# First token pair of a hybrid encoder layer on Trainium2: who squares x, who copies the transposes, and when the gates' small matrices are asked for

## The chip, the cores and the metric

One Trainium2 chip, 8 cores. Each core runs the same program on one of the eight sequences of the batch, without exchange between cores. The time of a run is the device time in microseconds (us) of the slowest core. Engines by their names in the profile: PE (TensorE, matrix products), DVE (VectorE), ACT (ScalarE), POOL (GpSimd), SP (SyncE, which here only issues transfers). Transfers run on 16 DMA engines that all queues of a core share.

## What is computed

One layer on x of shape (8, 4096, 1024) with float32 in and out. Cut to what matters here:

```python
mod = jax.nn.silu(c) @ w_ada + b_ada
shift, scale, gate = jnp.split(mod, 3, axis=-1)
h = rmsnorm(x, g_norm) * (1.0 + scale[:, None]) + shift[:, None]
z = h @ w_in
(pv, pg, q, k, v, gg, a_low, mg_pool, mg_gla) = jnp.split(z, SPLIT_POINTS, axis=-1)
pooled = causal_multiscale_pool(pv)
y_pool = einsum(pooled, w_pool_group) * pool_scale * silu(pg)
log_a = log_sigmoid(a_low @ w_alpha_up + b_alpha) / 16
o = rmsnorm(gla_chunked(q, k, v, log_a), g_gla_head)     # causal gated linear attention
y_gla = o * silu(gg)
merged = sigmoid(mg_pool) * (y_pool @ w_pool_out) + sigmoid(mg_gla) * (y_gla @ w_gla_out)
y = rmsnorm(x + gate[:, None] * (merged @ w_out), g_final)
```

## The kernel before

The 4096 tokens of a core are worked through in four **pairs** of 1024 tokens; a pair is two tiles (a = 0 and 1) of 512 tokens, and a tile is four rows of 128 tokens. One list, made by `all_stages`, sets the order of the work on every engine: each engine walks the whole list and does its own part of each entry, so two entries that stand one behind the other in the list stand so on each engine that has a part in both. An entry is (stage, pair, number). Semaphores, written out by hand, tie the engines together.

The first pair starts with nothing on the chip. Its entries are:

- `xs` s: row s of x has been loaded by SP (L898, all eight rows asked for at the start, straight after the small `cols`). ACT squares it and sums (L513), POOL makes 1/sqrt of the mean (L829, L831). In the first pair POOL then issues two transfers more from a list called `head` (L832, L833).
- `xm` s: DVE scales row s into `xn` in bf16 (L649).
- `xb` i: PE transposes 8 blocks of 128 x 128 into one PSUM bank (L393), four entries for tile 0 and four for tile 1; each waits for the four `xm` of its tile. In the first pair ACT copies the bank to `hT` (L517); in later pairs DVE does, with scale and shift in the same instruction (L657).
- `ada` j, `mod` j: eight times, PE multiplies silu(c) with a piece of w_ada (L400), DVE adds the biases (L661, L662) and applies scale and shift to block j of `hT` (L668). The first `mod` waits for all eight copies of transposes. Between them `vc` adds one block of the product with the first weight block v0 for seven rows at once (L379).
- `al` (a_low, L410, needs the matrix `wal`), `up` (the product with w_alpha_up, L417, needs the tile `w_up`), and the rest of v (L424, needs block v1 from its ninth row on); then q, k and all that follows (L368 is the line of most products).

**What feeds them.** POOL issues every transfer that casts float32 to bf16, and all of those are on one queue, which the profile calls q0. SP's transfers, plain ones, are on q1. Before, POOL issues at its start `wal` (L806: 128 partitions x 8 pieces of 16 numbers, that is 1024 small packets) and four copies of w_alpha_up into `w_up` (L808: 64 packets), and then a fixed sequence: three transfers of `head` at once (ada 0, ada 1, block v0), and two more behind the POOL part of each `xs`: ada 2 and 3, ada 4 and 5, ada 6 and 7, blocks v1 and q, block k and the pooling weights, block gg0. A piece of ada is 128 packets that write 512 KB (1 MB read), a block writes 1 MB (2 MB read), in 128 packets too; a row of x is 128 packets of 4 KB. SP's next transfers are four that repeat a vector on all partitions (L908 to L911, 128 packets each), when the last `mod` is done (L907).

Of the kernel before, what the change touches and what calls it, by code (L numbers as in the profile page):

```python
# [9 lines left out]
BF16 = mybir.dt.bfloat16  # L10
# [108 lines left out]

def all_stages():  # L120
    out = []
    for a in range(2):
        for s in range(4):
            out += [("xs", 0, 4 * a + s), ("xm", 0, 4 * a + s)]
        out += [("xb", 0, 4 * a + i) for i in range(4)]
    for j in range(8):
        out += [("ada", 0, j), ("mod", 0, j)] + ([("vc", 0, j - 1)] if j else [])
    out += [("vc", 0, 7)] + [("v", 0, i) for i in range(NACC)]
    rest = []
    for p in range(NP):  # L130
        f, qk = front(p)
        for n, g in enumerate(f):
            if n and rest:
                out += rest.pop(0)
            out += g
        out += qk + middle(p) + back(p)
        rest = [g for s in range(4, 8) for g in rows_out(p, s)] + [[("fs", p, 7), ("fy", p, 6)], [("fy", p, 7)]]
    for g in rest:
        out += g
    return out  # L140
# [32 lines left out]
def build_nc():  # L173
# [15 lines left out]
    wal_d = din("w_al", [128, 8, 16])  # L189
    wup_d = din("w_alpha_up", [16, 512])  # L190
# [26 lines left out]
    with ExitStack() as es:  # L217
# [29 lines left out]
        w_up = sb("w_up", [128, 512], BF16)  # L247
        wal = sb("wal", [128, 8, 32], BF16)
# [14 lines left out]
        hT = [sb(f"hT{a}", [128, 8, T], BF16) for a in range(2)]  # L263
# [43 lines left out]
        S = {n: es.enter_context(nc.semaphore(n)) for n in names}  # L307
# [28 lines left out]
        def bk(key, w=512):  # L336
            return PS[:, bank[key] * 512:bank[key] * 512 + w]
# [166 lines left out]
        def _(act):  # L504
# [3 lines left out]
            for key in order:  # L508
                st, p, i = key
                n = n_of(key)  # L510
                if st == "xs":
                    act.wait_ge(x_in[i], 16 * (p + 1))
                    act.activation(out=xn[i], in_=xt[i % 2] if p else x0[i], func=AF.Square, accum_out=xss[:, i:i + 1]).then_inc(S["x_sq"], 1)  # L513
                elif st == "xb" and p == 0:
                    a, kp = divmod(i, 4)
                    act.wait_ge(S["xb_ps"], n)
                    act.copy(out=hT[a][:, 2 * kp:2 * kp + 2, :], in_=bk(key).bitcast(BF16).rearrange("p (k t) -> p k t", k=2)).then_inc(S["xb_sb"], 1)  # L517
                elif st == "al":
                    act.wait_ge(S["al_ps"], n)
                    if p:  # L520
# [2 lines left out]
                elif st == "up":  # L523
                    a, h = divmod(i, 4)
# [3 lines left out]
                elif st == "ln":  # L528
                    a, h = divmod(i, 4)
# [7 lines left out]
                elif st in ("q", "k"):  # L537
                    a, h = divmod(i, 4)
# [18 lines left out]
                elif st == "gg":  # L557
                    j, a = divmod(i, 2)
# [19 lines left out]
                elif st == "mgp":  # L578
                    j, a = divmod(i, 2)
# [7 lines left out]
                elif st == "mgg":  # L587
                    j, a = divmod(i, 2)
# [31 lines left out]
        def _(dve):  # L620
# [22 lines left out]
            for key in order:  # L643
# [3 lines left out]
                if st == "xm":  # L647
                    dve.wait_ge(S["x_rs"], n)
                    dve.tensor_scalar(out=xn[i], in0=xt[i % 2] if p else x0[i], scalar1=xrs[:, i:i + 1], scalar2=None, op0=ALU.mult).then_inc(S["x_xn"], 1)  # L649
                elif st == "xb" and p:  # L650
                    a, kp = divmod(i, 4)
                    dve.wait_ge(S["xb_ps"], n)
                    dve.wait_ge(S["mgg_ps"], 16 * p)
# [137 lines left out]
        def _(pool):  # L791
# [10 lines left out]
            pool.wait_ge(S["pool_set"], 4)  # L802
            pool.tensor_copy(out=ident[:, :], in_=tif).then_inc(S["pool_set"], 1)
            pool.tensor_copy(out=trimask[:, :], in_=ttf).then_inc(S["pool_set"], 1)
            pool.wait_ge(S["dve_zero"], 2)
            pool.dma_start(out=wal[:, :, 0:16], in_=wal_d).then_inc(S["wal_in"], 16)  # L806
            for g in range(4):
                pool.dma_start(out=w_up[32 * g:32 * g + 16, :], in_=wup_d).then_inc(S["wup_in"], 16)  # L808
            pool.wait_ge(S["dve_set"], 1)
            head = [("ada", 0), ("ada", 1), seq[0]] + [("ada", j) for j in range(2, 8)] + [seq[n] for n in range(1, 4)] + [("wg", 0), seq[4]]  # L810

            def issue_head(n):
                for _q in range(n):
                    if head:
                        a, b = head.pop(0)
                        if a == "ada":
                            pool.dma_start(out=ada[b], in_=wa_d[b].rearrange("p (w k m) -> p w k m", w=2, k=8)).then_inc(ada_in[b], 16)
                        elif a == "wg":
                            pool.dma_start(out=wg, in_=wg_d.rearrange("p (g k n) -> p g k n", g=4, k=2)).then_inc(S["wg_in"], 16)
                        else:  # L820
                            cast(a, b)

            issue_head(3)
            for key in order:
                st, p, i = key
                n = n_of(key)
                if st == "xs":
                    pool.wait_ge(S["x_sq"], n)
                    pool.tensor_scalar(out=xrs[:, i:i + 1], in0=xss[:, i:i + 1], scalar1=1.0 / D, scalar2=EPS, op0=ALU.mult, op1=ALU.add).then_inc(S["x_var"], 1)  # L829
                    pool.wait_ge(S["x_var"], n)  # L830
                    pool.tensor_tensor(out=xrs[:, i:i + 1], in0=xrs[:, i:i + 1], in1=mhalf[:, 0:1], op=ALU.pow).then_inc(S["x_rs"], 1)  # L831
                    if p == 0:  # L832
                        issue_head(2)  # L833
                elif st == "hin":
                    j, a = divmod(i, 2)
                    pool.wait_ge(S["k_sb"], 8 * p + 8)
                    if i >= 4:
                        pool.wait_ge(S["pl"], n - 4)
                        if a:
                            pool.wait_ge(S["h_out"], 8 * p + j - 1)  # L840
                    if a:
                        pool.wait_ge(S["pv_sb"], n - 1)
                        pool.tensor_copy(out=pvh[i % 4][:, 0:16], in_=pvh[(i - 1) % 4][:, 512:528]).then_inc(S["h_in"], 1)
                    else:
                        if p:
                            pool.wait_ge(S["h_out"], 8 * (p - 1) + j + 1)
                        pool.tensor_copy(out=pvh[i % 4][:, 0:16], in_=hist[:, j, :]).then_inc(S["h_in"], 1)
                elif st == "win" and i % 2:
                    j = i // 2
                    pool.wait_ge(S["pv_sb"], n)  # L850
                    pool.wait_ge(S["h_in"], n - 1)
                    pool.tensor_copy(out=hist[:, j, :], in_=pvh[i % 4][:, 512:528]).then_inc(S["h_out"], 1)
                    if key in keeps:
                        pool.wait_ge(S["wsum"], scan_no[key] + 1)
                        pool.tensor_copy(out=lsum[:, j:j + 1], in_=wsum[scan_no[key] % 2][:, 511:512]).then_inc(S["l_out"], 1)
                elif st == "yp":
                    j, a = divmod(i, 2)
                    pool.wait_ge(S["pl"], n)
                    pool.wait_ge(S["pg_sb"], n)
                    if p:  # L860
                        pool.wait_ge(S["wgo_sb"], 16 * p)
                    pool.tensor_tensor(out=ypool[a][:, j, :], in0=pl[i % 3], in1=spg[i % 4], op=ALU.mult).then_inc(S["yp"], 1)  # L862
                elif st == "st":
                    pool.wait_ge(S["sq"], n)
                    if n > 2:
                        pool.wait_ge(S["on"], n - 2)
                    pool.tensor_scalar(out=rsq[:, i % 2, :], in0=ssq[:, i % 2, :], scalar1=1.0 / 256, scalar2=EPS, op0=ALU.mult, op1=ALU.add).then_inc(S["var"], 1)
                    pool.wait_ge(S["var"], n)
                    pool.tensor_tensor(out=rsq[:, i % 2, :], in0=rsq[:, i % 2, :], in1=mhalf[:, 0:4], op=ALU.pow).then_inc(S["rs"], 1)
                elif st == "wgo":  # L870
                    a, j = divmod(i, 8)
                    pool.wait_ge(S["wgo_sb"], n)
                    pool.wait_ge(S["wpo_sb"], 16 * p + 16)
                    pool.tensor_tensor(out=t1[a][:, j, :], in0=t1[a][:, j, :], in1=tmp[tmp_no[key] % 3][:, :], op=ALU.add).then_inc(S["mrg"], 1)  # L874
                elif st == "fs":
                    pool.wait_ge(S["f_sq"], n)
                    if n > 8:
                        pool.wait_ge(S["f_y"], n - 8)
                    pool.tensor_scalar(out=rsy[:, i:i + 1], in0=ssy[:, i:i + 1], scalar1=1.0 / D, scalar2=EPS, op0=ALU.mult, op1=ALU.add).then_inc(S["f_var"], 1)
                    pool.wait_ge(S["f_var"], n)  # L880
                    pool.tensor_tensor(out=rsy[:, i:i + 1], in0=rsy[:, i:i + 1], in1=mhalf[:, 0:1], op=ALU.pow).then_inc(S["f_rs"], 1)
                for nx in after.get(key, ()):
                    if loads[nx][0] == "cast":
                        pool.wait_ge(S[st + "_ps"], n)
                        if key in (("wo", 0, 14), ("wo", 0, 15)):
                            pool.wait_ge(wo_out[i % 2], 16)
                        cast(*nx)
# [116 lines left out]
```

## Time and profile before

| | us |
|---|---|
| median of 3 runs | 1271.28 (1271.06 to 1271.84) |
| profiled execution, its own time | 1270.67 |
| its span on the slowest core, core 6 | 1269.1 |
| PE busy | 1223.7 (96% of the span) |
| DVE, ACT, POOL busy | 607.8, 500.4, 353.9 |
| PE busy from 0 to 20 us | 2.22 |
| PE busy from 20 to 60 us | 25.82 |
| PE busy from 60 to 1265 us | 1195.68 |

The span runs from the first to the last instruction of the core. A row of the timeline gives start and length, then engine, line, written and read tiles; an idle time in brackets with its releaser. In a landing, the first time counts from the issue to the last byte's semaphore. Rows of the timeline merge instructions of one kind.

### The profile page before, as it was taken

What the parts mean: (1) busy time and instruction counts of PE and PEld (TensorE: products, weight loads), DVE (VectorE), ACT (ScalarE), POOL (GpSimd) and SP (SyncE); (2) the same over time, 40 slices, a digit from 0 to 9 for tenths busy, and PEclk for the clock granted to TensorE, in tenths of its full rate; (3) what the DMA queues carried; (4) which work ended last, traced back from release to release, by engine and by line L of the source; (5) the groups of instructions that cost most, each with busy time, mean ns of one, the idle gap of its engine ahead of it and who ended that gap; (6) DMA issues with size and microseconds to landing.
All of it is one profiled execution on the core that took longest, in us unless ns stands there. A gap on an engine that the chain in (4) does not pass through costs nothing.

```text
span 1269.1 us, 22089 instructions; the slowest of 8 cores (1266.0 to 1269.1 us)
## 1 busy us (share of the span) xinstructions
PE 1223.7 (96%) x6576; PEld 599.2 (47%) x6576; DVE 607.8 (48%) x992; ACT 500.4 (39%) x1062; POOL 353.9 (28%) x534
## 2 busy tenths in 40 slices
PE   1899999999999999999999999999999999999997
PEld 1445554454444455454444454545444445555443
DVE  3453565446573146362565226544357324635135
ACT  4162445342154445534035344544215444542402
POOL 6000344214420045221431015421342004521043
PEclk9999999999999999999999999999999999999999
DMA  9996822796379314752178633454237931383103
GB/s 207 169 169 108 185 36 67 152 197 147 78 189 219 84 34 68 147 136 84 34 174 178 179 67 67 76 142 117 67 72 188 217 73 34 68 183 67 67 1 133
DMA packets 29504, 148.47 MB, mean 117 GB/s; under 512 B 4368, under 2 KB 4560, under 8 KB 18384
## 3 DMA queue, kind: packets, MB, share of 16 engines
q0 software_dynamic: 12544, 78.22, 37.3%
q1 hardware_dynamic: 16848, 68.84, 16.1%
q8 instruction: 60, 0.98, 0.3%
q14 instruction: 52, 0.43, 0.1%
HBM read 204.29 MB, written 20.97 MB: 177 GB/s over the span
## 4 chain that ended last, share of the span: by engine, by line
PE 91%; DMA 4%; DVE 1%; POOL 1%; issue 1%; ACT 0%; POOLq 0%; DVEq 0%; ACTq 0%; SPq 0%
PE ps L368 66%; PE ps L465 9%; PE ps L424 8%; DMA yp<-w_ada 3%; PE ps L500 1%; PE ps L487 1%; PE ps L488 1%; PE ps L494 1%; DMA rw<-x 1%; PE ps L393 1%; POOL t L874 1%; PE ps L442 1%; PE ps L417 1%; PE ps L477 1%; PE ps L471 1%
## 5 line engine op out<-in xcount | busy, mean ns | idle before, releaser
L368 PE MATMUL ps<-hT,slot 128*128 128x512 bf16 x2944 | 652.7, 379 | 1.1 <-ACT t L586 0.9
L368 PEld LDWEIGHTS ps<-hT,slot 128*128 128x128 bf16 x2944 | 285.5, 98 | 329.1 <-issue 2.4
L797 POOL DMA_DIRECT2D slot<-w_blocks x70 | 43.1, 616 | 403.8 <-PE ps L368 285.7
L465 PE MATMUL ps<-slot,t 128*128 128x512 bf16 x512 | 119.8, 379 | 3.3 <-POOL t L874 3.3
L368 PE MATMUL ps<-sgg,slot 128*128 128x512 bf16 x512 | 117.7, 379 | 0.0
L368 PE MATMUL ps<-yp,slot 128*128 128x512 bf16 x512 | 113.9, 379 | 0.0
L424 PE MATMUL ps<-slot,hT 128*128 128x512 bf16 x456 | 104.9, 379 | 0.0
L874 POOL TENSOR_TENSOR t<-t,tmp 128x512 bf16<-128x512 bf16 x64 | 76.4, 1195 | 100.7 <-DVE tmp L773 100.7
L617 ACT ACTIVATE junkf<-yo 128x1024 bf16<-128x1024 f32 x27 | 28.4, 1052 | 141.4 <-DVE yo L785 141.4
L685 DVE TENSOR_TENSOR rqk<-ps,rw 128x512 bf16<-128x512 f32 x64 | 44.2, 691 | 82.8 <-PE ps L368 57.7
L752 DVE SCALAR_TENSOR_TENSOR G_f<-G_f,decay,ps 128x256 f32<-128x256 f32 x128 | 53.0, 477 | 61.3 <-PE ps L494 61.2
L465 PEld LDWEIGHTS ps<-slot,t 128*128 128x128 bf16 x512 | 49.7, 98 | 64.9 <-issue 5.7
L773 DVE TENSOR_TENSOR tmp<-ps,yp 128x512 f32<-128x512 f32 x64 | 44.2, 691 | 70.0 <-PE ps L368 63.6
L368 PEld LDWEIGHTS ps<-yp,slot 128*128 128x128 bf16 x512 | 49.8, 98 | 56.8
L862 POOL TENSOR_TENSOR yp<-rw 128x512 bf16<-128x512 f32 x64 | 73.5, 1162 | 11.0 <-ACT rw L577 11.0
L368 PEld LDWEIGHTS ps<-sgg,slot 128*128 128x128 bf16 x512 | 49.2, 98 | 55.5
L743 DVE TENSOR_TENSOR scs<-ps,trimask 128x512 bf16<-128x512 f32 x32 | 22.1, 689 | 111.0 <-PE ps L477 111.0
L424 PEld LDWEIGHTS ps<-slot,hT 128*128 128x128 bf16 x456 | 43.9, 98 | 55.3 <-issue 3.4
L738 DVE TENSOR_TENSOR t<-ps,t 128x512 bf16<-128x512 f32 x64 | 44.2, 690 | 48.0 <-PE ps L368 48.0
L609 ACT ACTIVATE S_bf<-G_f,decay 128x256 bf16<-128x256 f32 x128 | 54.5, 496 | 29.0 <-DVE G_f L752 29.0
L591 ACT ACTIVATE yp<-ps 128x512 bf16<-128x512 f32 x64 | 37.6, 594 | 71.2 <-PE ps L368 71.0
L785 DVE TENSOR_TENSOR yo<-ps,yo 128x512 f32<-128x512 f32 x54 | 37.3, 690 | 51.7 <-PE ps L465 41.1
(123 smaller groups left out, 1321.7 us busy)
## 6 DMA issues: line engine op xcount, KB each, us to landing
slot<-w_blocks POOLq DMA_DIRECT2D x70, 1024.0 KB, 11.7
rw<-x SPq DMA_DIRECT2D x29, 512.0 KB, 7.9
yo<-x SPq DMA_DIRECT2D x27, 512.0 KB, 6.9
y<-yo SPq DMA_DIRECT2D x27, 512.0 KB, 5.6
slot<-wscr SPq DMA_DIRECT2D x12, 1024.0 KB, 5.2
y<-rw SPq DMA_DIRECT2D x5, 512.0 KB, 2.7
rv<-x SPq DMA_DIRECT2D x4, 512.0 KB, 7.9
rqk<-x SPq DMA_DIRECT2D x4, 512.0 KB, 12.7
```

Of the source, the lines that this page charges most:

```text
L368: m = pe.matmul(bk(key), lhsT=slot[:, k, j * 128:(j + 1) * 128], rhs=rhs3[:, k, :], start=(k == 0), stop=(k == 7))
L424: m = pe.matmul(bk(key), lhsT=hT[s // 4][:, k, (s % 4) * 128:(s % 4 + 1) * 128], rhs=sl[:, k, :], start=(k == 0), stop=(k == 7))
L465: m = pe.matmul(bk(key), lhsT=t1[s // 4][:, k, (s % 4) * 128:(s % 4 + 1) * 128], rhs=sl[:, k, :], start=(k == 0), stop=(k == 7))
L591: act.activation(out=ypool[a][:, j, :], in_=bk(key), func=AF.Sigmoid).then_inc(S["mgg_sb"], 1)
L609: m = act.activation(out=S_bf[:, h, :], in_=G_f[:, h, :], func=AF.Copy, scale=decay[:, p % 2, h, i:i + 1])
L685: dve.tensor_tensor(out=(qd if st == "q" else kinv)[:, i, :], in0=bk(key), in1=edge[m % 4], op=ALU.mult).then_inc(S[st + "_sb"], 1)
L738: dve.tensor_tensor(out=t1[a][:, j, :], in0=bk(key), in1=t1[a][:, j, :], op=ALU.mult).then_inc(S["wpo_sb"], 1)
L752: m = dve.scalar_tensor_tensor(out=G_f[:, h, :], in0=G_f[:, h, :], scalar=decay[:, pp % 2, h, pi:pi + 1], in1=pD[:, h * 256:(h + 1) * 256] ...
L773: dve.tensor_tensor(out=tmp[q % 3][:, :], in0=bk(key), in1=ypool[a][:, j, :], op=ALU.mult).then_inc(S["wgo_sb"], 1)
L797: pool.dma_start(out=slots[num[(p, b)] % NSLOT][:, :, :].rearrange("p k n -> p (k n)"), in_=wb_d[WROW[b]]).then_inc(slot_in["cast", num[(p ...
L862: pool.tensor_tensor(out=ypool[a][:, j, :], in0=pl[i % 3], in1=spg[i % 4], op=ALU.mult).then_inc(S["yp"], 1)
L874: pool.tensor_tensor(out=t1[a][:, j, :], in0=t1[a][:, j, :], in1=tmp[tmp_no[key] % 3][:, :], op=ALU.add).then_inc(S["mrg"], 1)
```

## The change

Three things, all in the first pair.

1. `all_stages` puts the copies of the first tile's transposes (`xb` 0 to 3) behind the squares and scalings of the first six rows, where they stood behind those of the first four. The second tile's stay behind all eight.
2. The first pair's copies from PSUM to `hT` go from ACT to DVE, one instruction for 128 x 1024 elements as before.
3. The transfers of `wal` and `w_up`, which stood first on POOL, stand behind the two transfers of `head` that follow `xs` 3.

```diff
--- before.py
+++ after.py
@@ -119,10 +119,11 @@
 
 def all_stages():
     out = []
-    for a in range(2):
-        for s in range(4):
-            out += [("xs", 0, 4 * a + s), ("xm", 0, 4 * a + s)]
-        out += [("xb", 0, 4 * a + i) for i in range(4)]
+    for s in range(8):
+        out += [("xs", 0, s), ("xm", 0, s)]
+        if s == 5:
+            out += [("xb", 0, i) for i in range(4)]
+    out += [("xb", 0, 4 + i) for i in range(4)]
     for j in range(8):
         out += [("ada", 0, j), ("mod", 0, j)] + ([("vc", 0, j - 1)] if j else [])
     out += [("vc", 0, 7)] + [("v", 0, i) for i in range(NACC)]
@@ -511,10 +512,6 @@
                 if st == "xs":
                     act.wait_ge(x_in[i], 16 * (p + 1))
                     act.activation(out=xn[i], in_=xt[i % 2] if p else x0[i], func=AF.Square, accum_out=xss[:, i:i + 1]).then_inc(S["x_sq"], 1)
-                elif st == "xb" and p == 0:
-                    a, kp = divmod(i, 4)
-                    act.wait_ge(S["xb_ps"], n)
-                    act.copy(out=hT[a][:, 2 * kp:2 * kp + 2, :], in_=bk(key).bitcast(BF16).rearrange("p (k t) -> p k t", k=2)).then_inc(S["xb_sb"], 1)
                 elif st == "al":
                     act.wait_ge(S["al_ps"], n)
                     if p:
@@ -647,7 +644,11 @@
                 if st == "xm":
                     dve.wait_ge(S["x_rs"], n)
                     dve.tensor_scalar(out=xn[i], in0=xt[i % 2] if p else x0[i], scalar1=xrs[:, i:i + 1], scalar2=None, op0=ALU.mult).then_inc(S["x_xn"], 1)
-                elif st == "xb" and p:
+                elif st == "xb" and p == 0:
+                    a, kp = divmod(i, 4)
+                    dve.wait_ge(S["xb_ps"], n)
+                    dve.tensor_copy(out=hT[a][:, 2 * kp:2 * kp + 2, :], in_=bk(key).bitcast(BF16).rearrange("p (k t) -> p k t", k=2)).then_inc(S["xb_sb"], 1)
+                elif st == "xb":
                     a, kp = divmod(i, 4)
                     dve.wait_ge(S["xb_ps"], n)
                     dve.wait_ge(S["mgg_ps"], 16 * p)
@@ -802,10 +803,6 @@
             pool.wait_ge(S["pool_set"], 4)
             pool.tensor_copy(out=ident[:, :], in_=tif).then_inc(S["pool_set"], 1)
             pool.tensor_copy(out=trimask[:, :], in_=ttf).then_inc(S["pool_set"], 1)
-            pool.wait_ge(S["dve_zero"], 2)
-            pool.dma_start(out=wal[:, :, 0:16], in_=wal_d).then_inc(S["wal_in"], 16)
-            for g in range(4):
-                pool.dma_start(out=w_up[32 * g:32 * g + 16, :], in_=wup_d).then_inc(S["wup_in"], 16)
             pool.wait_ge(S["dve_set"], 1)
             head = [("ada", 0), ("ada", 1), seq[0]] + [("ada", j) for j in range(2, 8)] + [seq[n] for n in range(1, 4)] + [("wg", 0), seq[4]]
 
@@ -831,6 +828,11 @@
                     pool.tensor_tensor(out=xrs[:, i:i + 1], in0=xrs[:, i:i + 1], in1=mhalf[:, 0:1], op=ALU.pow).then_inc(S["x_rs"], 1)
                     if p == 0:
                         issue_head(2)
+                        if i == 3:
+                            pool.wait_ge(S["dve_zero"], 2)
+                            pool.dma_start(out=wal[:, :, 0:16], in_=wal_d).then_inc(S["wal_in"], 16)
+                            for g in range(4):
+                                pool.dma_start(out=w_up[32 * g:32 * g + 16, :], in_=wup_d).then_inc(S["wup_in"], 16)
                 elif st == "hin":
                     j, a = divmod(i, 2)
                     pool.wait_ge(S["k_sb"], 8 * p + 8)
```

POOL's instructions at the start, before. `sgg` and `yp` hold the pieces of ada, `slot` a weight block, `xrs` the factors of the rows of x:

```order
10 L804 CAST trimask<-junkf 128x128
11 L806 DMA wal<-w_al 128x8x16
12 L808 DMA w_up<-w_alpha_up 16x512 x4
13 L817 DMA sgg<-w_ada 128x2048 x2
14 L797 DMA slot<-w_blocks 128x4096
15 L829 TENSOR_SCALAR xrs<-xss 128x1
16 L831 TENSOR_TENSOR xrs<-xrs,mhalf 128x1
17 L817 DMA sgg<-w_ada 128x2048 x2
18 L829 TENSOR_SCALAR xrs<-xss 128x1
```

The same place now:

```order
10 L805 CAST trimask<-junkf 128x128
11 L814 DMA sgg<-w_ada 128x2048 x2
12 L798 DMA slot<-w_blocks 128x4096
13 L826 TENSOR_SCALAR xrs<-xss 128x1
14 L828 TENSOR_TENSOR xrs<-xrs,mhalf 128x1
15 L814 DMA sgg<-w_ada 128x2048 x2
16 L826 TENSOR_SCALAR xrs<-xss 128x1
17 L828 TENSOR_TENSOR xrs<-xrs,mhalf 128x1
```

and further on, where the small matrices now stand, behind the blocks v1 and q (x2):

```order
20 L828 TENSOR_TENSOR xrs<-xrs,mhalf 128x1
21 L814 DMA yp<-w_ada 128x2048 x2
22 L826 TENSOR_SCALAR xrs<-xss 128x1
23 L828 TENSOR_TENSOR xrs<-xrs,mhalf 128x1
24 L798 DMA slot<-w_blocks 128x4096 x2
25 L833 DMA wal<-w_al 128x8x16
26 L835 DMA w_up<-w_alpha_up 16x512 x4
27 L826 TENSOR_SCALAR xrs<-xss 128x1
28 L828 TENSOR_TENSOR xrs<-xrs,mhalf 128x1
29 L798 DMA slot<-w_blocks 128x4096
30 L816 DMA yo<-w_pool_group 128x2048
```

The two small loads moved from the head of the queue to behind eight pieces of ada and three blocks.

DVE before, the scalings of the rows of x and then the first piece of ada (`rv` and `rqk` hold the rows of x in the first pair, `rw` the scaled rows):

```order
15 L641 COPY tmp<-sc_bf 128x1024
16 L649 TENSOR_SCALAR rw<-rv,xrs 128x1024 x4
17 L649 TENSOR_SCALAR rw<-rqk,xrs 128x1024 x4
18 L661 TENSOR_TENSOR shc<-ps,cols_sb 128x1
19 L662 SCALAR_TENSOR_TENSOR g1c<-ps,cols_sb 128x1
20 L668 TENSOR_SCALAR hT<-hT,g1c,shc 128x512 x2
```

DVE's same stretch now:

```order
15 L638 COPY tmp<-sc_bf 128x1024
16 L646 TENSOR_SCALAR rw<-rv,xrs 128x1024 x4
17 L646 TENSOR_SCALAR rw<-rqk,xrs 128x1024 x2
18 L650 COPY hT<-ps 128x1024 x4
19 L646 TENSOR_SCALAR rw<-rqk,xrs 128x1024 x2
20 L650 COPY hT<-ps 128x1024 x4
21 L662 TENSOR_TENSOR shc<-ps,cols_sb 128x1
22 L663 SCALAR_TENSOR_TENSOR g1c<-ps,cols_sb 128x1
23 L669 TENSOR_SCALAR hT<-hT,g1c,shc 128x512 x2
```

Four copies stand ahead of the last two scalings, and four behind them. On ACT nothing stands between the fourth and the fifth square any more.

## Rows read from the trace of the kernel before

**Rows 1.** page, part 4: chain that ended last, shares of the span

```profile
PE 91%; DMA 4%; DVE 1%; POOL 1%; issue 1%; ACT 0%; POOLq 0%; DVEq 0%; ACTq 0%; SPq 0%
```

**Rows 2.** chain of waits, 0 to 80 us: start, length, what

```profile
1.49 5.48 DMA rv<-x
...
15.26 38.09 DMA yp<-w_ada
```

**Rows 3.** waits of the matmul engine, whole span: total, times, longest

```profile
PE ps L465 <- POOL t L874: 3.3, 5, 0.9
```

**Rows 4.** timeline, 0 to 40 us: start, length, engine, line, tiles

```profile
2.93 1.11 POOL L806 DMA_DIRECT2D wal<-w_al  x1
...
5.22 0.07 DVE L635 MEMSET fixt<- 128x16 f32 x1
...
6.40 1.12 POOL L817 DMA_DIRECT2D sgg<-w_ada  x2
...
9.40 0.75 DVE L649 TENSOR_SCALAR rw<-rv,xrs 128x1024 bf16<-128x1024 f32 x1 [3.08 <-POOL xrs L831]
...
16.74 1.56 POOL L797 DMA_DIRECT2D slot<-w_blocks  x2
...
30.91 0.75 DVE L649 TENSOR_SCALAR rw<-rqk,xrs 128x1024 bf16<-128x1024 f32 x1 [0.51 <-POOL xrs L831]
...
37.03 0.56 PE L400 MATMUL ps<-sc_bf,sgg 128*128 128x1 bf16 x16 [1.65 <-ACT hT L517]
```

**Rows 5.** timeline, 53 to 58 us

```profile
53.59 0.54 PE L400 MATMUL ps<-sc_bf,yp 128*128 128x1 bf16 x16 [1.01 <-DMA yp<-w_ada]
...
54.76 0.73 DVE L668 TENSOR_SCALAR hT<-hT,g1c,shc 128x512 bf16<-128x512 bf16 x2 [0.25 <-DVE g1c L662]
55.58 0.33 SPq L908 DMA_DIRECT2D yo<-pool_scale  x1
...
57.24 0.62 PE L410 MATMUL ps<-hT,wal 128*32 128x512 bf16 x8
```

**Rows 6.** line L898, loads of x: starts, and times to landing

```profile
L898 SPq DMA_DIRECT2D rqk<-x x4: 648/740/968, 3.5 to 6.1; - x4
...
DMA to landing us min/median/max: 5.5/10.3/13.8
```

**Rows 7.** DMA issues: wal, then v1, then v1 with q: median to landing

```profile
wal<-w_al POOLq DMA_DIRECT2D x1, 32.0 KB, 17.2
...
slot<-w_blocks POOLq DMA_DIRECT2D x1, 1024.0 KB, 43.1
...
slot<-w_blocks POOLq DMA_DIRECT2D x2, 1024.0 KB, 46.8
```

**Rows 8.** DMA queues, 10 to 16 us: packets, MB, share of 16 engines

```profile
q1 hardware_dynamic: 511, 1.86, 93.9%
q0 software_dynamic: 512, 0.02, 12.8%
```

**Rows 9.** DMA queues, 22 to 50 us: packets, MB, share of 16 engines

```profile
q0 software_dynamic: 1132, 4.72, 103.0%
```

**Rows 10.** DMA queues, 53.4 to 59.6 us: packets, MB, share of 16 engines

```profile
q0 software_dynamic: 138, 1.00, 101.2%
```

**Rows 11.** DMA queues, 70 to 80 us: packets, MB, share of 16 engines

```profile
q0 software_dynamic: 238, 1.19, 76.4%
q1 hardware_dynamic: 244, 0.60, 19.1%
```

**Rows 12.** groups by form, VectorE reading PSUM: busy us, mean ns

```profile
L657 DVE TENSOR_SCALAR hT<-ps,g1c,shc 128x512 bf16<-128x512 bf16 x48 | 23.7, 536 | 0.0
...
L766 DVE TENSOR_TENSOR sgg<-ps,sgg 128x1024 bf16<-128x1024 bf16 x32 | 22.0, 689 | 61.4 <-PE ps L500 42.2 <-ACT sgg L562 19.1
L678 DVE CAST rv<-ps 128x512 bf16<-128x512 f32 x32 | 21.2, 680 | 6.3 <-PE ps L424 5.1 <-PE ps L379 0.6
```

**Rows 13.** timeline, ScalarE's second four copies of transposes

```profile
32.91 3.76 ACT L517 COPY hT<-ps 128x1024 bf16<-128x1024 bf16 x4 [6.13 <-PE ps L393]
```


## Prediction, made before the changed kernel was run

> **What bounds the kernel now.** I read first the shares of the chain that ended last [rows 1]: PE has 91% of it and DMA 4%, some 50 us. The same chain in order of time [rows 2] says where these are: one wait of 38.09 us, from 15.26 to 53.35, for the eighth piece of w_ada. After it the chain is PE alone, and the waits of PE over the whole span [rows 3] hold nothing later to take up a delay: the largest that remains is 3.3 us in five pieces. So whatever moves the first `al` product (L410, at 57.24 [rows 5]) moves the end by the same amount, and the question is when that product starts. Today it stands 1.01 us behind the landing of ada 7 [rows 5]; just behind that limit is a second one, PE's own chain from 37.03 on [rows 4].
>
> The next thing to see is what the DMA engines do. From 10 to 16 us q1 (x) has 511 packets and q0 has 512 [rows 8], and later, with large packets on both, 244 and 238 [rows 11]: **while both queues have work, an engine takes one packet from each in turn.** From 10 to 16 us q0's packets are those of `wal`, tiny: 512 of them take 12.8% of the engines, 24 ns each, while x moves 1.86 MB in 6 us, 0.31 MB/us. `wal` was asked for at 2.93 and lands 17.2 us later, at 20.1 [rows 4, 7], with x, whose last row lands at 6.1 + 13.8 = 19.9 [rows 6]. So `wal` costs x nothing, and keeps the pieces of ada, which queue behind it, away from x.
>
> **Part 1, the small matrices leave the head of the queue; cost to x.** POOL reaches ada 0 at 5.3 (when DVE's last clearing ends) instead of 6.40 [rows 4]. The first packet comes some time after: SP's load of 55.58 [rows 5] has no packet on q1 until 59.6 [rows 10], thus over 4 us; and `wal` had to be flowing by 10. I take 10 us, between 9.3 and 11. By then x has some 3.2 rows in: the first lands at 6.97 [rows 2], the others (19.9 - 6.97) / 7 = 1.85 us apart. The other 4.8 rows now take turns with ada 0, ada 1, block v0, ada 2 and ada 3, of as many packets each. Alone, q0 writes 4.72 MB in 28 us [rows 9], and reads twice that, 0.337 MB/us. A row (0.52 MB) beside a piece of ada (1.05 MB read) is 1.57 / 0.337 = 4.7 us, beside v0 (2.1 MB) 7.8 us. Sum 3.8 x 4.7 + 7.8 = 25.7, so x 7 lands at about 36 instead of 19.9. Bounds: 28 if x hides wholly behind q0's packets (3.8 x 3.1 + 6.2 = 18), 38 with five rows left.
>
> What that costs PE: from landing to scaled row took 10.15 - 6.97 = 3.2 us for row 0 [rows 2, 4]. Row 7 is scaled at 39.2; today at 31.66 [rows 4]. That is +7.5 us for the second tile's transposes and all behind them. The wait of 1.0 for ada 7 goes.
>
> **Part 2, ScalarE squares on, VectorE copies.** Squares on arrival are worth something only if x has arrived. Today ACT's first four copies hold the squares of rows 4 to 7, whose data are there; with row 7 at 36 nothing is left of that gain. It is not the order of the engines that counts then but the landing. The four copies behind the last transposes take ACT 3.76 us [rows 13]. DVE's nearest form, bf16 from PSUM with a constant (L657), takes 536 ns for 512 columns, 1.07 for 1024; from below the product of L766 with 689 ns for 1024, from above the cast of float32, 2 x 680 [rows 12]. Four are 4.3, between 2.8 and 5.4: I take +0.5, between -1.0 and +1.7. The first tile's four copies and the scalings of rows 4 and 5 wait for no one that PE needs: PE cannot start the second tile before row 7. ACT has nothing else then. If x came early, this cover would be gone, and the copies ahead of rows 6 and 7 would cost up to 4 us there.
>
> PE's chain so gives the first `al` at 57.24 + 7.5 + 0.5 - 1.0 = **64.2** (56 to 67).
>
> **Part 3, where the small matrices stand now.** They are asked for behind v1 and q, so on q0 they move when q has. Today v1 and q are asked for at 16.74, v1 lands 43.1 later at 59.8, q at 67.8 (the mean of both is 46.8, the second issue 0.6 later) [rows 4, 7]. The first `al` reads `wal` at 57.24: **the queue would give it ten microseconds too late** if nothing else moved. What moves: ada no longer waits behind `wal`. At 10 us x still has 2.5 MB, ada 8.4, v0 2.1, together 13.0 / 0.337 = 38.6 us, and ada 7 lands at 49 instead of 53.3. Today the same arithmetic from 19.9 on gives 31.2 us for 10.5 MB where 33.4 passed; half of this loss kept makes 50. v1 alone takes 59.8 - 53.35 = 6.45 (1.00 MB in 6.2 us [rows 10]), q the same without SP's loads beside it: q lands at 63. `wal` has 64 packets for each engine, 64 x 24 ns = 1.5 us [rows 8], when nobody takes turns with it. So `wal` lands at **64.5** (62 to 68, the last if ada 7 stays at 53.3). `w_up` needs 64 packets more and has 4.4 us until `up` asks for it.
>
> A sentence aside: the Trainium skill ("DMA: Bandwidth & Descriptors", section "Bandwidth") has about 10.5 ns for each packet of a small transfer; by it, an estimate, `wal` would take 0.7 us and land 0.8 us earlier, where the rows have 24 ns. And its section "Queues, rings and completion order" says that an engine drains a packet of several descriptors from one ring before it switches, which for these 1024 small pieces would mean fewer turns than 64 for each engine; the rows show one for one, and the measurement decides.
>
> **The sum.** The first `al` starts at the later of 64.2 and 64.5, against 57.24: +7.3 us. On the profiled execution that is a span of 1269.1 + 7.3 = 1276.4 and a time of 1270.67 + 7.3 = 1278.0; on the median, 0.6 higher, 1278.6. Two causes of nearly one size lie over each other, so if one fails the other still holds most of the loss.
>
> **Rivals.**
> - *The small matrices meet SP's loads.* When the last `mod` is done (1.74 us before `al`, so at 62.5 here) SP asks for four vectors, 128 packets each, and over 4 us later they take turns with q0. At about 66.5, with `wal` done at 64.5, there are 2 us between. If q lands later than 66, each of `wal`'s packets waits for one of theirs: 32 for each engine at 1.69 / 8 = 0.21 us [rows 8] are 6.8 us more, on top of a late q: `al` near 73, +16 us, 1287. For it: on one of eight cores it is enough. Against: q must be 3 us later than reckoned.
> - *PE's chain alone.* `wal` lands by 62 and x is as late as figured: 1278.2; with x 7 at 33, 1275.5.
> - *x isn't slowed.* If turns were not one for one, x 7 lands at 20 and ada 7 (50) gates PE, but `al` still waits for `wal`: 1278.5.
> - *Faster.* x is not slowed and q0 brings the small matrices early enough, by another order than asked for. Then ada 7's landing decides: `al` at 50 + 3.9 (57.24 - 53.35) = 53.9, 3.3 us earlier, 1268. It takes both; rows 8, 11 speak against the first, and the landings in the order of issue (ada 7 at 53.35, v1 at 59.8, q at 67.8) against the second.
> - *No change.* Rows and `wal` each late by so little (x 7 at 29, `wal` by 59) that they cancel against the wait that goes: 1271.
>
> **How the numbers follow.** Forecast 0.60; meeting SP's loads 0.14; PE's chain alone 0.08; x not slowed 0.08; faster 0.05; no change 0.05. Within 0.2%, 2.5 us, is about what a measurement of this kernel can tell from no change. Slower by more: 0.90; same 0.05; faster 0.05. The range reaches from 1274 (x 7 at 32 and `wal` at 61) to 1288, the first rival with its price, so that only the last two cases and a part of the tails are left out.
>
> **What would show it.** In the new profile: the last row of x landing at 33 to 38; on q0 and q1 equal packet counts between 12 and 30 us, with q0's megabytes near q1's; ada 7 landing at 48 to 51 and no wait of PE for it; the second tile's transposes at about 39; the four DVE copies 4.3 us together; `al` with a wait for the landing of `wal`, or none if PE's chain is the later one; `wal` landing about 1.5 us behind q; from `al` on the same lengths as before. It would be wrong if x still landed at 20, if small transfers overtook the blocks, or if the delay of `al` were given back before the end.

## The result and the profile after

The changed kernel takes 1285.62 us (median of 4, 1283.72 to 1287.52) against 1271.24 before: ratio 1.0109, 95% interval 1.0094 to 1.0124. It is slower, by 14.4 us. The forecast was slower, 1278.6, and the range 1274 to 1288 held the time, but the loss is nearly twice the 7.3 us that the sum gave, and the time lies near the first rival's 1287. Times in us are medians over all executions of a kernel; the ratios and their intervals leave out the few in which a part of the cores ran for longer at a lower granted clock.

The page of the changed kernel, its slowest core (again core 6, span 1282.2): PE's busy time, PE in 40 slices, and the shares of the chain that ended last.

```profile
PE 1225.2 (96%) x6576; PEld 599.6 (47%) x6576; DVE 614.1 (48%) x1000; ACT 493.3 (38%) x1054; POOL 354.7 (28%) x534
...
PE   1689999999999999999999999999999999999997
...
PE 91%; DMA 3%; DVE 1%; issue 1%; POOL 1%; another core or an unknown queue 1%; ACT 1%; SPq 0%; POOLq 0%; DVEq 0%; ACTq 0%
```

PE has the same work (1225.2 busy against 1223.7) in a span that is 13.1 us longer. So the time is all idle time of PE, and the slices put it at the very start. The timeline of the first 90 us, where the rows answer to [rows 4, 5]:

```profile
5.91 1.29 POOL L814 DMA_DIRECT2D sgg<-w_ada  x2 [3.07 <-DVE fixt L632]
...
16.15 1.56 POOL L798 DMA_DIRECT2D slot<-w_blocks  x2
...
17.69 0.91 POOL L833 DMA_DIRECT2D wal<-w_al  x1
...
36.04 0.75 DVE L646 TENSOR_SCALAR rw<-rqk,xrs 128x1024 bf16<-128x1024 f32 x1 [4.03 <-POOL xrs L828]
...
36.94 3.57 PE L394 MATMUL ps<-ident,rw 128*128 128x128 bf16 x32 [16.17 <-DVE rw L646]
...
40.62 0.69 DVE L650 COPY hT<-ps 128x1024 bf16<-128x1024 bf16 x1 [0.16 <-PE ps L394]
...
41.67 0.56 PE L401 MATMUL ps<-sc_bf,sgg 128*128 128x1 bf16 x16 [1.16 <-DVE hT L650]
...
56.98 0.54 PE L401 MATMUL ps<-sc_bf,yp 128*128 128x1 bf16 x16
...
58.98 0.33 SPq L910 DMA_DIRECT2D yo<-pool_scale  x1
...
68.86 1.04 PE L411 MATMUL ps<-hT,wal 128*32 128x512 bf16 x8 [8.14 <-DMA wal<-w_al]
```

Row 7 of x is scaled at 36.04 instead of 30.91, PE's first piece of ada starts at 41.67 instead of 37.03, and its eighth at 56.98 with no wait for the transfer. The first `al`, which could follow at 60.7, starts at 68.86 instead of 57.24. PE's waits over the span, against [rows 3]:

```profile
PE ps L394 <- DVE rw L646: 33.4, 2, 17.2
PE ps L411 <- DMA wal<-w_al: 8.1, 1, 8.1
PE ps L466 <- POOL t L876: 3.2, 5, 0.8
```

The 8.1 us for `wal` are the new wait (in the chain's shares above it stands as "another core or an unknown queue"); the 3.2 us at L466 are what they were. Where the time on the way went, the loads of x show, against [rows 6] (the last issue of the eight is at 5.6 and lands 28.0 later, at 33.6 instead of 19.9):

```profile
L900 SPq DMA_DIRECT2D rqk<-x x4: 516/672/739, 3.4 to 5.6; - x4
...
DMA to landing us min/median/max: 4.8/10.9/28.0
```

and the queues from 12 to 30 us (packets, MB, share of 16 engines), against [rows 8]:

```profile
q0 software_dynamic: 439, 2.13, 71.8%
q1 hardware_dynamic: 440, 1.61, 30.2%
```

439 packets to 440: one for one again, but q0's now carry 2.13 MB, where `wal`'s 512 small ones of [rows 8] carried 0.02. x moves 1.61 MB in 18 us, 0.09 MB/us; it was 0.31. Finally the landings of v1 (issued at 16.15), q (the second issue of that row, at 17.17) and `wal` (17.69), against [rows 7]:

```profile
slot<-w_blocks POOLq DMA_DIRECT2D x1, 1024.0 KB, 40.8
...
slot<-w_blocks POOLq DMA_DIRECT2D x1, 1024.0 KB, 46.8
wal<-w_al POOLq DMA_DIRECT2D x1, 32.0 KB, 51.0
```

v1 lands at 56.9, q at 64.0, `wal` at 68.7, 4.7 us behind q. Three stretches show how: 58 to 62.3 us (first the packets by size, then q0, which is alone but for one packet), 60.8 to 62.2 (q0 alone), and 62.3 to 68, beside SP's vectors on q1:

```profile
DMA packets 462, 0.64 MB, mean 148 GB/s; under 512 B 376, under 2 KB 388, under 8 KB 388
...
q0 software_dynamic: 461, 0.62, 100.6%
```

```profile
q0 software_dynamic: 361, 0.18, 118.4%
```

```profile
q0 software_dynamic: 755, 0.45, 67.0%
q1 hardware_dynamic: 128, 0.40, 43.3%
```

So a good third of `wal`'s 1024 small packets had moved before the first packet of the vectors, at 62.3, while other engines still worked on q. Most of the rest had moved by the landing of q too (from 62.3 to 64.0 us 489 packets under 512 B, beside 27 of q1); what was held up beside the vectors is the last of it.

On core 3, whose PE is so late that SP's vectors come behind `wal`, the landings of q (issued at 19.3) and `wal` (19.84) are

```profile
slot<-w_blocks POOLq DMA_DIRECT2D x1, 1024.0 KB, 45.3
...
DMA to landing us min/median/max: 46.9/46.9/46.9
```

that is 64.6 and 66.7, 2.1 us apart. Core 7 is like it: q lands at 66.5 and `wal` at 69.05, 2.5 us behind, and q1 has no packet there before 70.0.

What stands behind `al` is longer too. Busy time of each engine by stretches; behind POOL's stand the granted clock, the DMA share and GB/s:

```profile
60.00:68.00 8.00, 0.71 (x4) 0.10 (x2) 3.80 (x7) 0.00 (x0) 0.00 (x0) 0.84 1.10 147
68.00:72.00 4.00, 3.14 (x14) 0.96 (x15) 0.00 (x0) 0.59 (x1) 0.00 (x0) 0.50 1.06 154
72.00:76.00 4.00, 4.00 (x24) 1.50 (x23) 0.69 (x1) 1.17 (x2) 0.60 (x1) 0.96 0.93 147
```

PE waits 8 us, and then runs at a granted clock of 0.50, its lower level of 1.2 GHz, from 68 to 72 us. The first product of q in the kernel before, and in the changed one:

```profile
75.72 1.03 PE L368 MATMUL ps<-hT,slot 128*128 128x512 bf16 x4
```

```profile
88.97 1.24 PE L369 MATMUL ps<-hT,slot 128*128 128x512 bf16 x5
```

From `al` to there it took 75.72 - 57.24 = 18.48 us, and now 88.97 - 68.86 = 20.11: 1.63 more. The sum on core 6 is then closed: 11.62 (`al` later) + 1.63 (lower clock) = 13.25, against 13.1 in the span. Over the eight cores of the same execution, from their timelines:

| core | 0 | 1 | 2 | 3 | 4 | 5 | 6 | 7 |
|---|---|---|---|---|---|---|---|---|
| `al` before | 55.69 | 56.28 | 57.24 | 56.82 | 55.33 | 58.22 | 57.24 | 55.60 |
| `al` after | 67.01 | 66.06 | 66.08 | 66.87 | 65.59 | 66.70 | 68.86 | 69.22 |
| of it waiting for `wal` | 2.95 | 4.96 | 4.42 | 1.33 | 4.26 | 2.29 | 8.14 | 1.38 |
| from `al` to q, after | 18.47 | 21.20 | 20.15 | 18.47 | 20.16 | 18.48 | 20.11 | 18.48 |

All eight wait for `wal`. The four that wait 4.26 us or more have the lower clock behind it, 1.6 to 2.7 us; the four that wait 2.95 or less have not. Core 7 starts `al` last of all, at 69.22, without having met the vectors: its last row of x landed at 41.3 and its PE was ready only at 67.8. Core 6, at 68.86, is the slowest in the end by the lower clock behind its longer wait.

### The profile page after: what moved, and what is told of

Same layout as the page of the kernel before. It is cut to its first block, busy times and chain, and to the rows that moved or that the text cites. A ratio compares the mean times of both kernels' runs of the same rounds, so it can differ in the third digit from the quotient of the medians.

```text
span 1282.2 us, 22089 instructions; the slowest of 8 cores (1277.5 to 1282.2 us)
## 1 busy us (share of the span) xinstructions
PE 1225.2 (96%) x6576; PEld 599.6 (47%) x6576; DVE 614.1 (48%) x1000; ACT 493.3 (38%) x1054; POOL 354.7 (28%) x534
## 4 chain that ended last, share of the span: by engine, by line
PE 91%; DMA 3%; DVE 1%; issue 1%; POOL 1%; another core or an unknown queue 1%; ACT 1%; SPq 0%; POOLq 0%; DVEq 0%; ACTq 0%
PE ps L369 66%; PE ps L466 9%; PE ps L425 8%; DMA rqk<-x 2%; PE ps L380 1%; PE ps L501 1%; PE ps L488 1%; PE ps L489 1%; PE ps L495 1%; PE ps L394 1%; DMA rw<-x 1%; PE ps L443 1%; PE ps L418 1%; PE ps L478 1%
## 5 line engine op out<-in xcount | busy, mean ns | idle before, releaser
L466 PE MATMUL ps<-slot,t 128*128 128x512 bf16 x512 | 119.8, 379 | 3.2 <-POOL t L876 3.2
L466 PEld LDWEIGHTS ps<-slot,t 128*128 128x128 bf16 x512 | 49.7, 98 | 64.7 <-issue 5.5
L774 DVE TENSOR_TENSOR tmp<-ps,yp 128x512 f32<-128x512 f32 x64 | 44.2, 691 | 70.2 <-PE ps L369 65.2
```

The source lines that it names most:

```text
L466: m = pe.matmul(bk(key), lhsT=t1[s // 4][:, k, (s % 4) * 128:(s % 4 + 1) * 128], rhs=sl[:, k, :], start=(k == 0), stop=(k == 7))
L774: dve.tensor_tensor(out=tmp[q % 3][:, :], in0=bk(key), in1=ypool[a][:, j, :], op=ALU.mult).then_inc(S["wgo_sb"], 1)
```

## The experiments

My theory: there are two causes, both from part 3. The pieces of ada, no longer behind `wal`, take turns with x and make PE late (A); and `wal`, behind v1 and q, is later still (B). The rivals: the engines' new order costs (part 1 and 2); the number of `wal`'s packets and the meeting with SP's vectors make B (the first rival of the prediction), not the place behind q alone. The loss in each ratio is against runs of the kernel before on the same chip.

**Parts 1 and 2 alone.** The changed kernel with its small matrices first again:

```diff
+            pool.wait_ge(S["dve_zero"], 2)
+            pool.dma_start(out=wal[:, :, 0:16], in_=wal_d).then_inc(S["wal_in"], 16)
+            for g in range(4):
+                pool.dma_start(out=w_up[32 * g:32 * g + 16, :], in_=wup_d).then_inc(S["wup_in"], 16)
             pool.wait_ge(S["dve_set"], 1)
...
-                        if i == 3:
-                            pool.wait_ge(S["dve_zero"], 2)
...
```

> The changed kernel with its small matrices back at the head of POOL's queue; the squares in one go and VectorE's copies stay. Theory (part 3 of the change is the whole loss: x takes turns with ada, and wal stands behind v1 and q): x 7 lands at 20 again, the second tile's transposes start at about 24 instead of 32, but ada 7 still lands at 53 and gates the first al, so al within 0.5 of 57.2 and 1270.5 to 1271.5 us. Rival (the new work of VectorE and the order of the copies cost): some of the loss stays, 1274 us or more.

Ratio 0.9999 (0.9975 to 1.0023), 1272.16 us beside 1273.28. The second tile's transposes start at 26.6 to 28.0 us over the cores, 4 to 7 us earlier than before, and nothing comes of it. PE's waits on the slowest core:

```profile
PE ps L401 <- DMA yp<-w_ada: 3.8, 4, 1.7
```

The gain of part 1 turns into waits for the pieces of ada, whose last still lands where it did. And on this core the clock pays for them: PE waits in short pieces, and the granted clock falls from 50 us on,

```profile
50.00:54.00 4.00, 2.76 (x23) 1.11 (x23) 1.02 (x4) 0.00 (x0) 0.00 (x0) 0.77 1.00 170
54.00:58.00 4.00, 3.89 (x25) 1.71 (x26) 1.02 (x4) 0.00 (x0) 0.00 (x0) 0.50 1.05 182
```

so that `al` follows the last piece of ada after 5.7 us (54.11 to 59.84) where [rows 5] have 3.65. So parts 1 and 2 together neither cost nor bring anything that can be measured; the loss is part 3. What each of the two would do by itself was not run.

**Part 3 alone.** The kernel before, the five transfers moved as in the change.

```diff
-            pool.wait_ge(S["dve_zero"], 2)
-            pool.dma_start(out=wal[:, :, 0:16], in_=wal_d).then_inc(S["wal_in"], 16)
...
                     if p == 0:
                         issue_head(2)
+                        if i == 3:
+                            pool.wait_ge(S["dve_zero"], 2)
+                            pool.dma_start(out=wal[:, :, 0:16], in_=wal_d).then_inc(S["wal_in"], 16)
...
```

> The kernel before with only the small matrices moved behind v1 and q; ScalarE copies and squares in the old order. Theory: all of the loss and half a microsecond more, since ScalarE's four copies are 0.5 longer than VectorE's: x 7 lands at 33 to 37, al waits for wal, 1284 to 1288 us. Rival (the engines' part costs): 1271 to 1278 us.

Ratio 1.0119 (1.0093 to 1.0145), 1286.52 us: the whole loss. The wait on its slowest core:

```profile
PE ps L410 <- DMA wal<-w_al: 10.5, 1, 10.5
```

**A without B.** The small matrices stay late, but ahead of v1 and q:

```diff
                     if p == 0:
-                        issue_head(2)
                         if i == 3:
...
+                        issue_head(2)
```

> The changed kernel with the small matrices one step earlier on POOL: behind ada 7, ahead of v1 and q. Takes away the wait of al for wal and leaves x taking turns with ada. Theory: wal lands at about 55, al follows PE's own chain (60.7 on the core that was slowest, up to 67.8 on the core whose x lands last), no drop of the clock behind it; slowest core decides, 1275 to 1280 us. Rival (wal's place is the whole loss): 1271 us.

Ratio 1.0052 (1.0035 to 1.0070), 1277.85 us. The queues from 12 to 30 us, and PE's last piece of ada and first `al`:

```profile
q0 software_dynamic: 448, 2.16, 70.7%
q1 hardware_dynamic: 444, 1.62, 32.1%
```

```profile
59.39 0.54 PE L401 MATMUL ps<-sc_bf,yp 128*128 128x1 bf16 x16
...
63.05 0.62 PE L411 MATMUL ps<-hT,wal 128*32 128x512 bf16 x8
```

Turns one for one, and `al` directly behind PE's own chain, no wait, no lower clock. A is worth 0.52%, 6.6 us, by itself.

**B without A.** `wal`'s 1024 packets are sent once more at the head, to a place that nobody reads; the real ones stay late.

```diff
...
+                        dve.wait_ge(S["wal2_in"], 16)
...
+            pool.dma_start(out=view(r_t1, 0, (8, 32), BF16)[:, :, 0:16], in_=wal_d).then_inc(S["wal2_in"], 16)
             pool.wait_ge(S["dve_set"], 1)
```

> The changed kernel with wal's 1024 small packets sent once more at the head of POOL's queue, into a place that nobody reads; the wal that is used stays late. Takes away the turns of x with ada and leaves the late wal. Theory: x 7 lands at 20 to 21, PE's chain would reach al at 57 or earlier, al still waits for wal until 66 to 70, PE idle for 9 to 13 us with the lower clock behind it: 1282 to 1287 us. Rival (the turns of x are what makes wal late too, or what costs): 1275 us or less.

Ratio 1.0190 (1.0167 to 1.0213), 1297.38 us: B is there without A, but I expected 1282 to 1287 and it is slower than the changed kernel. x is in time (the second tile's transposes at 28.5 to 30.3 over the cores), and the slowest core's wait is

```profile
PE ps L411 <- DMA wal<-w_al: 20.3, 1, 20.3
```

On core 0 the queues from 57 to 70 us:

```profile
q1 hardware_dynamic: 545, 1.61, 63.7%
q0 software_dynamic: 876, 0.69, 40.1%
```

PE is done with ada at 55, so SP asks for its four vectors earlier, their packets start at 57.0 to 59.5 over the cores, ahead of every late packet of `wal`, and now they meet q and `wal`. The late x of the changed kernel had kept most of them away. B depends on when PE gets there, which my theory did not have; the prediction's first rival did.

**The same, without the meeting.** SP's vectors wait for both `al`:

```diff
-                if key == ("mod", 0, 7):
+                if key == ("al", 0, 1):
                     sp.wait_ge(S["mod"], 8)
+                    sp.wait_ge(S["al_ps"], 2)
```

> The kernel with the small packets twice (at the head, and the ones used late), and SP's four vectors asked for only when both al have run, so that they meet nobody. Theory (wal's packets wait turn by turn for those of the vectors, which the faster start of PE had brought forward to 58 us): wal lands about 4 us behind q, at 67 to 70 instead of 71 to 77, and the time falls by 4 to 8 us, to 1288 to 1292. Rival (the vectors have nothing to do with it, the queue of POOL is just longer by the second set of packets): 1295 us or more.

Ratio 1.0096 (1.0076 to 1.0115), 1283.21 us: about 12 us less, more than I expected. The wait for `wal` on the slowest core is halved:

```profile
PE ps L411 <- DMA wal<-w_al: 10.4, 1, 10.4
```

This is B without A and without the meeting, and it costs more than the changed kernel does without the meeting (1.0069, next). `al` starts at 63.5 to 67.2 us over the cores, about where it does there (63.3 to 66.1), but each of the eight waits 8.3 us or more and has the lower clock behind it: 19.9 to 21.1 us from `al` to q, where five of the eight cores take 18.5 there. So A and B do not add up: a PE that is late anyway hides part of the wait for `wal`, and the clock that goes with it.

**And in the changed kernel itself,** the same edit:

> The changed kernel with one thing more: SP asks for its four vectors when both al have run. Prices the meeting of wal with the vectors in the changed kernel itself. Theory: on the cores whose wal lands before 66.5 nothing changes; on the slowest (wal at 68.7 and 69) up to 2.5 us go, the other cores are within 2: 1282 to 1285 us. Rival (the vectors cost the changed kernel nothing): as the changed kernel, 1285.5 us.

Ratio 1.0069 (1.0057 to 1.0082), 1279.80 us. I expected 1282 to 1285: the meeting costs the changed kernel 0.40% of its 1.09%, some 5 us. A alone cost 0.52%, so the place behind q adds little to it in the 0.69% that is left. The wait on the slowest core is

```profile
PE ps L411 <- DMA wal<-w_al: 5.1, 1, 5.1
```

and on core 0, where q (issued at 17.2, 44.9 to landing) lands at 62.1, `wal`, issued at 17.70, lands 1.3 us behind it, at 63.4:

```profile
DMA to landing us min/median/max: 45.7/45.7/45.7
```

**Fewer packets, late.** The changed kernel, `wal` loaded contiguously in 128 packets and spread by ScalarE, which has nothing to do there:

```diff
-                        pe.wait_ge(S["wal_in"], 16)
+                        pe.wait_ge(S["walc"], 1)
...
                 elif st == "al":
+                    if key == ("al", 0, 0):
+                        act.wait_ge(S["wal_in"], 16)
+                        act.wait_ge(S["dve_zero"], 2)
+                        act.copy(out=wal[:, :, 0:16], in_=view(r_t1, 0, (8, 16), BF16)).then_inc(S["walc"], 1)
...
-                            pool.dma_start(out=wal[:, :, 0:16], in_=wal_d).then_inc(S["wal_in"], 16)
+                            pool.dma_start(out=view(r_t1, 0, (128,), BF16), in_=wal_d.rearrange("p k n -> p (k n)")).then_inc(S["wal_in"], 16)
```

> The changed kernel with wal loaded contiguously in 128 packets and spread by ScalarE; it stays behind v1 and q. Theory (wal's packets cost 4 us alone and more beside SP's vectors; eight for each engine cost under one): wal lands within 1.5 us of q, at about 62 to 65, x is as late as in the changed kernel, al at 61 to 67 by core, hardly a wait, no clock drop on most cores: 1277 to 1281 us. Rival (the wait was for q's place in the queue alone): 1283 us or more.

Ratio 1.0069 (1.0055 to 1.0084), 1279.56 us, the same as with SP's vectors out of the way. Taking away 56 of an engine's 64 turns, or the partner in them, is worth the same 5 us. The intervals are 1.8 us to either side, so the 1.5 us that the prediction gave the turns of `wal` alone can't be told from these two. What is left on the slowest core is a wait for q and a smaller meeting: its PE was ready at 59.1, q lands at 62.6, the vectors move from 60.9 on, and `wal` lands at 65.2:

```profile
PE ps L411 <- ACT wal L519: 6.7, 1, 6.7
```

**Fewer packets, first.** The same load in the kernel before, at its old place. Nothing is moved; only `wal` has 8 packets for each engine instead of 64.

> The kernel before, wal still first, but loaded into a contiguous place in 128 packets instead of 1024 and spread by a copy of ScalarE. Same bytes, same place in the queue, 8 packets for each engine instead of 64. Theory (what kept ada away from x was the number of wal's packets): ada starts at about 10 us, x 7 lands at 30 to 36, al at 59 to 64 without a wait for wal, 1275 to 1279 us. Rival (only the place in the program counts): 1271 us, or less since q0 is shorter.

Ratio 1.0044 (1.0028 to 1.0060), 1276.42 us. The queues from 12 to 30 us, and `al`, without a wait:

```profile
q0 software_dynamic: 478, 2.17, 69.9%
q1 hardware_dynamic: 475, 1.71, 32.2%
```

```profile
62.84 0.62 PE L410 MATMUL ps<-hT,wal 128*32 128x512 bf16 x8
```

A load with fewer packets, of the same bytes and in the same place, makes the kernel 5.6 us slower. It is the cleanest run for A: the 1024 small packets had been what kept ada away from x.

**Two candidates.** First `wal` between ada 1 and v0, `w_up` behind v1, on the changed kernel:

```diff
-            head = [("ada", 0), ("ada", 1), seq[0]] + [("ada", j) for j in range(2, 8)] + [seq[n] for n in range(1, 4)] + [("wg", 0), seq[4]]
+            head = [("ada", 0), ("ada", 1), ("wal", 0), seq[0]] + [("ada", j) for j in range(2, 8)] + [seq[1], ("wup", 0), seq[2], seq[3], ("wg", 0), seq[4]]
...
-            issue_head(3)
+            issue_head(4)
...
```

> A candidate: the changed kernel with wal behind ada 0 and ada 1 and ahead of v0, and w_up behind v1. Two rows of x take turns with ada, the others with wal's small packets. Theory: x 7 lands at 23 to 26, PE's chain would give al at 52 to 55, ada 7 lands 1 to 3 us earlier than with everything small at the head, al at 54 to 56: 1268 to 1270.5 us. Rival (the DMA engines lose what they gain elsewhere): 1271 us or more.

Ratio 1.0003 (0.9994 to 1.0013), 1271.09 us: no gain. On its slowest core ada 7 lands no earlier, and from it to `al` it takes 5.1 us, at a granted clock of 0.63:

```profile
53.26 0.55 PE L401 MATMUL ps<-sc_bf,yp 128*128 128x1 bf16 x16 [2.39 <-DMA yp<-w_ada]
...
58.39 0.61 PE L411 MATMUL ps<-hT,wal 128*32 128x512 bf16 x8
```

```profile
54.00:58.00 4.00, 4.00 (x13) 1.55 (x12) 1.66 (x6) 0.00 (x0) 0.00 (x0) 0.63 0.99 148
```

Then `wal` first in 128 packets, `w_up` behind v1, and ada held back by POOL itself until most of x is in:

```diff
-            issue_head(3)
...
-                        issue_head(2)
+                        issue_head((0, 3, 2, 2, 2, 2, 2, 9)[i])
```

> A candidate: squares in one go and VectorE's copies; wal first in 128 packets; POOL asks for ada 0, ada 1 and v0 only behind its part of row 1, so that their packets start at 15 to 16 us, behind most of x; w_up behind v1. Theory: x 7 lands at 21 to 25, ada 7 at 50 to 52.5 (two microseconds more than in the kernel before were spent on small packets), it still gates al, al at 54 to 56: 1268.5 to 1270.5 us. Rival (the time of q0's start is lost as before): 1271 us or more.

Ratio 0.9987 (0.9979 to 0.9996), 1269.01 us: 0.13% faster than the kernel before and 1.2% faster than the changed one. On its slowest core

```profile
52.38 0.54 PE L401 MATMUL ps<-sc_bf,yp 128*128 128x1 bf16 x16 [1.07 <-DMA yp<-w_ada]
...
56.04 0.61 PE L411 MATMUL ps<-hT,wal 128*32 128x512 bf16 x8
```

ada 7 still gates PE, and `al` is 1.2 us earlier than before. Which of its three edits brings this, or whether parts 1 and 2, which it keeps, are needed for it, was not separated.

## Why the prediction came out as it did

- **Direction and mechanism.** Both causes that the sum was built from are there, and each was shown alone (1.0052 for the turns of x, 1.0190 and 1.0096 for the late `wal` with and without SP's vectors). The end moved with the first `al`, and nothing was given back. The size was not right: 7.3 us were forecast and 14.4 measured, and that the range held it is due to its upper end, which was the first rival's.
- **x in turns with ada.** Forecast: x 7 at 36, PE's chain at 64.2. Core 6 had 33.6 and 60.7; over the cores the last row landed at up to 41.3 (core 7: issued at 5.9, 35.4 to landing) and the chain ended between 60.7 and 67.8. The bound of 38 was for one core, and core 7 is outside. The time is that of the slowest of eight cores, and the sum had no term for their spread.
- **VectorE's copies.** Forecast +0.5, measured -0.5: 0.69 us each, the lower bound, and mostly behind the transposes; from the first transpose to the first piece of ada it is 4.73 us (36.94 to 41.67) where ScalarE had 5.22.
- **Ada 7, q and `wal` alone.** Ada 7 no longer gates, as forecast. q was put at 63 and landed at 64.0. `wal` was to be 1.5 us behind q with nobody in turns; it is 1.3 (core 0 with the vectors late), 2.1 and 2.5 (cores 3 and 7 of the changed kernel). The kernel in which nobody meets it takes 1279.8, close to the 1278.6 of the forecast.
- **The step that failed** is "At about 66.5, with `wal` done at 64.5, there are 2 us between". The vectors were moving at 62.3: PE's chain ended 3.5 us earlier than reckoned, which brought SP's request to 58.98, and its first packets came 3.3 us later, not over 4. Some two thirds of `wal`'s packets were still to come then, and the last of them landed 4.7 us behind q. The margin of 2 us had two ends that were both uncertain by 3 us, and being early at one of them was enough; I had asked only whether q could be late. It is the first rival that happened on core 6, by an early PE and not by a late q, and without the meeting the kernel is some 5 us faster. That the time is so near the rival's 1287 is in part luck: its price was for a whole `wal` in turns behind a late q, 6.8 us, and what came was a part of it, and the lower clock behind the wait, which nobody had in a sum. On core 7 the other end gave way: with x at 41.3 and q at 66.5, `al` stands at 69.22 with no meeting at all.
- **What the sum did not have:** the lower clock behind the wait, 1.63 us on core 6. With q 1.0 later, `wal` 4.7 behind it instead of 1.5, and the clock, 7.3 becomes 13.1, the span's difference on core 6.
- **An estimate beside the sum.** The prediction works out 0.7 us for `wal` from 10.5 ns a packet, for the 64 packets of each engine. The Trainium skill ("DMA: Bandwidth & Descriptors", section "Bandwidth") has the figure for a small transfer of 64 packets, and `wal` has 1024; to take it for each engine was the prediction's own step, and no run here bears it out. The sum used the 24 ns of [rows 8].

## What to carry to other kernels

In these traces two queues that both had work took turns packet by packet, whatever the packets' sizes (512 to 511, 439 to 440). So ask of every transfer at the head of a queue not only what it costs but what it holds back: a load of many tiny packets beside an urgent one is nearly free and keeps bulk away from it, and the same load behind bulk, or beside another queue's large packets, is waited for turn by turn. And where a wait goes away upstream, ask which transfers it had kept apart: with the small packets sent twice, the faster start of PE made the late matrix later.

## What the runs showed that I had not expected

- One for one held wherever both queues had work throughout: 512 small to 511 large in the kernel before, 439 to 440 in the changed one. Around the landing of `wal` the counts are not equal (755 to 128, and 876 to 545), as the engines did not come to it together (small packets moved before 62.3 us, and the last of q landed at 64.0). The trace does not name a packet's engine, so that `wal` waited there turn by turn is argued from the two runs that took away the partner or the packets, and not counted.
- Fewer packets made the kernel slower, by 0.44%, where nothing else was changed.
- The clock fell behind waits that were no longer than a few microseconds: in the changed kernel behind those of 4.3 us or more, and not behind those up to 2.95 us. The length of the one wait does not settle it: with part 3 alone waits of 2.46 and 2.79 us (cores 6 and 7) had the lower clock behind them, with fewer packets one of 3.07 us (core 7) had not, and with parts 1 and 2 alone several short waits for ada, the longest 1.7 us, were followed by a granted clock of 0.50 on the slowest core. A PE that was ready early and then waited piece by piece paid 2 us for it there.
- The Trainium skill ("DMA: Bandwidth & Descriptors", section "Queues, rings and completion order") lets an engine drain a packet of several descriptors before it switches; the counts above are one record to one, also for records of 32 bytes. Equal counts alone would also come from turns of several records each; but from 10 to 16 us in the kernel before, the distances between the starts of `wal`'s records, summed over the cores, gather at 0.17 us, the length of one record of x (1.9 times the mean count), and hardly at their own 24 ns (1.2 times). The measurement decides.
